# The gates of a recurrence as four quarter-array products on one Trainium2 core

## The chip, the cores and the metric

The kernel runs on one core of a Trainium2 chip. The metric is the device time of one execution in microseconds (us), and of several executions the median. The engines are named as the profile names them: PE (TensorE, the matrix engine; its weight loads are PEld), DVE (VectorE), ACT (ScalarE), POOL (GpSimd) and SP (SyncE, which here issues transfers).

## The reference

One inference step of one layer over 640 tokens of width 1024: 512 latent tokens and 128 context tokens. A mixer (RG-LRU recurrence beside gated linear attention) is followed by a routed mixture of 16 experts. What the change touches is the input of the recurrence. All arithmetic is float32.

```python
z = jnp.einsum('btd,de->bte', h, w_in)            # h: (640 tokens, 1024)
xl, yl, q, k, v, og, gdn = jnp.split(z, IN_SPLITS, axis=-1)
xc = centred_conv(xl, conv_w, conv_b)             # 4 taps, per channel
xb = xc.reshape(B, T, LRU_BLOCKS, LRU_BS)         # 8 blocks of 64 channels
lr = jnp.einsum('btnc,sncd->sbtnd', xb, lru_wr).reshape(2, B, T, LRU_W) + lru_br
li = jnp.einsum('btnc,sncd->sbtnd', xb, lru_wi).reshape(2, B, T, LRU_W) + lru_bi
h_f, sf_f = rglru_scan(xc, lr[0], li[0], ...)     # sigmoid gates, forward and reverse
```

The two gates `lr` and `li`, each for two directions `s`, are products with block-diagonal weights: a block maps 64 channels to 64 channels.

## The kernel before

Channels lie on the 128 partitions and tokens along the free axis, so the 512 recurrence channels are four tiles, `ch` 0 to 3, of 128 partitions by 640 columns, two blocks of 64 in each. A gate of one tile, one direction and one kind is called `lr{ch}{s}{w}` (`w` 0 for `lr`, 1 for `li`). The weights `lruw` hold the two blocks on the diagonal of a 128x128 matrix that is zero elsewhere, so that one gate is one product on the whole array: `wide` (L1220) writes 512 columns and then 128.

Every engine's program is written out by hand, and semaphores join them. PE's order near the change is: `xl0` to `xl2` (projections of the layer input, eight steps `k` each, two matmuls a step), `gates(0, 0)`, `gates(0, 1)`, `xl3`, `gates(1, 0)`, `gates(1, 1)`, two modulation products `ad4` and `ad5`, `gd` (input of the decays, L1340 to L1344), `k0`, `g0` to `g3`, two short transposes, `k1`, the gates of tiles 2 and 3, `q0`, `q1`.

A product goes to one of three PSUM slots in turn. The list `ring` names the products in slot order; before a product starts, PE waits until the product three places ahead of it in that list was taken out by ACT or DVE (`start`, L1201). ACT takes the products in the order of the list `order`, which also gives the values of the counter `product_ready` that others wait for.

Around the change the other engines do this:

- ACT takes `xl` tiles (`take_xl`, L953 and L954), the gates (`take_gates`, one Tanh of 128x640 each, L975), adds a shift to half of the layer input (`shift_rows`, L967 and L968), and later takes `k1` (L993).
- DVE convolves each `xl` tile (`convolve`, L1839 to L1845; the last instruction adds to `conv_ready`), multiplies gates and input (`gate_input`, L1852), and shifts the other half of the layer input (`shift_rows`, L1823 and L1824). Its order is `convolve(0)`, `(1)`, `(2)`, `gate_input(0)`, `convolve(3)`, `gate_input(1)`, `shift_rows`.
- `gd` on PE waits for both halves of `shift_rows`:

```python
            pe.wait_ge(gdw_in, 16)
            pe.wait_ge(hT_ready, 2)
            dst = start("gd")
```

- POOL does nothing between its first memsets and a memset that waits for `g3` (L751). In the last part of the kernel it gathers and scatters rows by indirect transfers on its own queue (L776 and after).
- SP issues all weight loads, most of them behind waits for `product_ready`.

Farther on, PE computes sums of 64-row products in the same way as the change does, for the attention state (L1415): 64x64 weights, 128 columns, with the row half `half` and the column half `hh` changing from one matmul to the next, and the two row halves in two PSUM banks.

Of the kernel before, what the change touches and what calls it, by code (L numbers as in the profile page):

```python
# [12 lines left out]
P = 128  # L13
# [7 lines left out]
def hybrid_step(nc, x_prompt, x_sample, state_lru, state_gla, c, c_ctx, ada_w, ada_b, norm1_g, w_in,  # L21
# [43 lines left out]
    with ctx:  # L65
# [37 lines left out]


# [213 lines left out]
        def gates_order(ch):  # L318
            return [(f"lr{ch}{s}{w}", "A") for s in range(2) for w in range(2)]
# [7 lines left out]
        order += gates_order(0) + [("xl3", "A")] + gates_order(1)  # L327
        order += adaln(4, 5) + [("gd", "A"), ("k0", "A")]
        order += [(f"g{g}", "A") for g in range(4)] + turned(4, 5) + [("k1", "A")] + gates_order(2) + gates_order(3)
        order += [("q0", "A"), ("q1", "A")] + adaln(6, 7)  # L330
# [17 lines left out]
        ring += [f"hh{NT - 1}"]  # L348
        place = {name: n for n, name in enumerate(ring)}
# [52 lines left out]
        lruw_in = sem("lruw_in")  # L402
        piece_in = [sem(f"piece_in{i}") for i in range(3)]
# [100 lines left out]
        ov = {n: sem("ov_" + n) for n in ("tok", "w", "gx", "xT", "xg", "hid", "silu", "act", "aT", "at", "y", "g2", "yg", "z", "sq", "root", "rec", "fin", "out", "made", "sel",  # L504
# [49 lines left out]
        def _(sp):  # L554
# [22 lines left out]
            for wn, src in enumerate((lru_wr, lru_wi)):  # L577
                for s in range(2):
                    blocks = src[0, s].rearrange("(c h) a b -> h a c b", h=2)
                    for half in range(2):  # L580
                        sp.dma_start(lruw[half * LB:(half + 1) * LB, wn, s, :, half * LB:(half + 1) * LB],
                                     blocks[half]).then_inc(lruw_in, 16)
# [125 lines left out]
        def _(pool):  # L708
# [40 lines left out]

            wait_taken(pool, "g3")  # L750
# [86 lines left out]
            with pool.If(n_over > 0):  # L837
# [5 lines left out]
                with pool.Fori(0, NOV) as i:  # L843
                    with pool.If(n_over > i):
                        pool.wait_ge(ov["tok"], i + 1)
# [5 lines left out]
                        pool.wait_ge(ov["fin"], i + 1)  # L851
# [14 lines left out]
        def _(act):  # L866
# [104 lines left out]
            def take_gates(ch):  # L971
                for s in range(2):
# [71 lines left out]
            take_gates(0)  # L1044
            take_xl(3)
            take_gates(1)
# [136 lines left out]
            with act.If(n_over > 0):  # L1183
                with act.Fori(0, NOV) as i:
                    with act.If(n_over > i):
                        act.wait_ge(ov["hid"], i + 1)
                        A(sact[:, 0, :], ms[:, 0, 0:DE], ACT.Silu).then_inc(ov["silu"], 1)
                        act.wait_ge(ov["z"], i + 1)
# [9 lines left out]
        def _(pe):  # L1198
            mm = nc.tensor.matmul

            def start(name):  # L1201
# [15 lines left out]
                if n >= RING:  # L1217
                    wait_taken(pe, ring[n - RING])
# [138 lines left out]
            for ch in (2, 3):  # L1357
                gates(ch, 0)
                gates(ch, 1)
# [1139 lines left out]
```

## Time and profile before

| | |
|---|---|
| median of 3 runs | 557.26 us (557.21 to 574.5) |
| profiled execution | 557.62 us |
| its span, first to last instruction | 555.9 us |
| mean granted TensorE clock | 0.976 |
| PE busy | 519.2 us, 93% of the span |
| DVE busy | 288.7 us, 52% |
| ACT busy | 194.8 us, 35% |
| POOL busy | 86.6 us, 16% |

The profiled execution's own time is 1.72 us over its span. PE is busy nearly throughout; its records are the ends of pipelined matmuls and overlap. A float32 matmul shows as two records, so a count of 16 is eight matmuls. In a timeline the bracket behind a row tells how long the engine idled before it and what ended that.

### The profile page before, as it was taken

Reading aid. Unit: us, or ns where it says so; the run is one execution under the profiler, and the core shown is the slowest. Engines: PE = TensorE matmul, PEld = TensorE weight load, DVE = VectorE, ACT = ScalarE, POOL = GpSimd, SP = SyncE. Lnnn points to the kernel's source line nnn. Section 1 sums busy time; section 2 is a strip of 40 time slices with the busy share of each in tenths; the row PEclk is TensorE's granted clock in tenths of the full one; section 3 lists DMA queues with packets and bytes.
Section 4 is the critical chain, followed back from the end, with each engine's and each line's share of the span. In section 5 each row is a group of like instructions: output and inputs, shape, how many; then the busy total and the mean of one; then the engine's idle time right before and its main releaser. Section 6 shows DMA issues by size and latency. Waiting matters only on the chain.

```text
span 555.9 us, 7675 instructions
## 1 busy us (share of the span) xinstructions
PE 519.2 (93%) x2934; PEld 258.7 (47%) x2934; DVE 288.7 (52%) x634; ACT 194.8 (35%) x362; POOL 86.6 (16%) x100
## 2 busy tenths in 40 slices
PE   3899999999999999999999999989999999999980
PEld 1445545554443656556654445455533554333320
DVE  4431753958620394411144645557656656666661
ACT  6422369994331221153342112221000153334450
POOL 4000000000440202000000000004022255442413
PEclk9999999999999999999999999977999999999995
DMA  8996737103770870350002493467989999999611
GB/s 322 387 287 201 234 109 270 38 1 103 276 278 25 248 263 1 89 199 0 1 1 94 175 380 146 162 251 273 403 323 378 415 409 412 398 382 396 217 57 70
DMA packets 62327, 120.52 MB, mean 217 GB/s; under 512 B 11649, under 2 KB 29394, under 8 KB 60626
## 3 DMA queue, kind: packets, MB, share of 16 engines
q1 hardware_dynamic: 54088, 104.23, 52.5%
q0 software_dynamic: 8064, 15.75, 7.8%
q8 instruction: 24, 0.39, 0.3%
q14 instruction: 13, 0.11, 0.1%
q10 hardware_dynamic: 138, 0.04, 0.0%
HBM read 112.36 MB, written 21.27 MB: 240 GB/s over the span
## 4 chain that ended last, share of the span: by engine, by line
PE 59%; DVE 3%; ACT 1%; DMA 1%; issue 1%; SPq 0%; POOL 0%; POOLq 0%; ACTq 0%; DVEq 0%
PE ps L1517 12%; PE ms L1622 11%; PE ps L1224 11%; PE ps L1656 5%; PE ms L1618 5%; PE ps L1652 3%; PE ps L1595 2%; PE ps L1571 2%; PE ps L1636 1%; DMA sg<-in_state_gla_dram 1%; PE ps L1450 1%; PE ps L1440 1%; PE ps L1394 1%; PE ps L1474 1%; PE ps L1415 1%
## 5 line engine op out<-in xcount | busy, mean ns | idle before, releaser
L1224 PE MATMUL ps<-r,wring 128*128 128x512 f32 (+1 forms) x512 | 143.5, 436 | 1.5 <-ACT mixT L1002 0.9
L1224 PEld LDWEIGHTS ps<-r,wring 128*128 128x128 f32 x512 | 78.9, 191 | 67.3 <-issue 66.3
L1517 PE MATMUL ps<-wring,mixT 128*128 128x512 f32 x160 | 73.2, 601 | 0.3 <-DVE mixT L2021 0.3
L1622 PE MATMUL ms<-wring,tmp 128*32 128x512 f32 x288 | 65.0, 594 | 0.0
L776 POOL DMA_INDIRECT mixT<-h_rows,slot_tok x13 | 17.2, 1322 | 178.3 <-DVE slot_tok L2184 169.2
L1517 PEld LDWEIGHTS ps<-wring,mixT 128*128 128x128 f32 x160 | 28.8, 190 | 30.0 <-issue 30.0
L1298 PE MATMUL ps<-wring,r 128*128 128x512 f32 x80 | 35.6, 598 | 0.5 <-issue 0.5
L1156 ACT ACTIVATE tmp<-ms 128x256 f32<-128x256 f32 x13 | 5.0, 383 | 76.5 <-PE ms L1622 47.8
L1167 ACT ACTIVATE tmp<-xres 128x512 f32<-128x512 f32 x20 | 12.6, 630 | 33.2 <-DVE xres L2371 33.2
L1298 PEld LDWEIGHTS ps<-wring,r 128*128 128x128 f32 x80 | 14.8, 190 | 19.9 <-issue 19.8
L2367 DVE TENSOR_TENSOR tmp<-ps,tmp 128x512 f32<-128x512 f32 x24 | 16.6, 691 | 13.4 <-PE ps L1656 8.8
L1622 PE MATMUL ms<-r,tmp 128*32 128x512 f32 x144 | 21.6, 594 | 0.4 <-DVE tmp L2238 0.4
L1622 PE MATMUL ms<-tmp 128*32 128x512 f32 x144 | 21.7, 594 | 0.0
L1622 PEld LDWEIGHTS ms<-wring,tmp 128*32 128x32 f32 x288 | 15.7, 110 | 12.5 <-issue 12.1
L2021 DVE TENSOR_TENSOR mixT<-mixT,gd 128x640 f32<-128x640 f32 x4 | 3.3, 825 | 34.5 <-ACT gd L1095 34.5
L1127 ACT ACTIVATE gd<-xres 128x512 f32<-128x512 f32 x10 | 6.3, 630 | 38.4 <-DVE xres L2061 38.4
L1224 PE MATMUL ps<-tmp 128*128 128x512 f32 (+1 forms) x64 | 18.1, 437 | 0.6 <-ACT tmp L975 0.5
L1656 PE MATMUL ps<-mixT,gd 128*32 128x512 f32 x72 | 18.1, 594 | 0.0
L1656 PE MATMUL ps<-wring,gd 128*32 128x512 f32 x96 | 18.1, 592 | 0.0
L794 POOL DMA_INDIRECT residual_rows<-xres,back_row x10 | 9.9, 987 | 51.3 <-DVE xres L2371 51.0
L2371 DVE TENSOR_TENSOR xres<-xres,tmp 128x512 f32<-128x512 f32 x24 | 16.6, 692 | 0.8
L2345 DVE COPY gd<-ps 128x256 f32<-128x256 f32 x13 | 5.5, 425 | 22.0 <-PE ps L1636 20.6
(392 smaller groups left out, 852.1 us busy)
## 6 DMA issues: line engine op xcount, KB each, us to landing
wring<-in_ada_w_dram SPq DMA_DIRECT2D x12, 2048.0 KB, 11.2
wring<-in_exp_w_dram SPq DMA_DIRECT2D x7, 2048.0 KB, 11.2
wring<-in_w_in_dram SPq DMA_DIRECT2D x16, 512.0 KB, 4.9
r<-in_exp_w_dram SPq DMA_DIRECT2D x4, 2048.0 KB, 13.7
wring<-in_exp_w_dram SPq DMA_DIRECT2D x8, 1024.0 KB, 6.9
tmp<-in_exp_w_dram SPq DMA_DIRECT2D x4, 2048.0 KB, 14.4
wring<-in_w_out_dram SPq DMA_DIRECT2D x2, 2048.0 KB, 12.3
vtok<-in_exp_w_dram SPq DMA_DIRECT2D x4, 1024.0 KB, 9.9
```

The source lines that it names most:

```text
L776: pool.indirect_dma_start(gx[:, b, :], None, h2_d[:, :], rows_at(slot_tok[:, e:e + 1]), bounds_check=N - 1, oob_is_err=False).then_inc(gx_ ...
L1167: A(sq[:, cols], xr[:, u % 3, cols], ACT.Square, accum_out=un[:, h, u:u + 1]).then_inc(z_sum, 1)
L1224: i = mm(d, lhsT, r, start=first, stop=last)
L1298: i = mm(dst[:, 0:512], hT[:, k, t * P:(t + 1) * P], w[:, k, :], start=(k == 0), stop=(k == KD - 1))
L1517: i = mm(product(f"mx{t}")[:, half * 512:(half + 1) * 512], mixT[:, k, t * P:(t + 1) * P], w[:, k, :], start=(k == 0), stop=(k == KD - 1))
L1571: mm(ps[:, 2, 0:3 * P], ident[:, :], sg0[:, 0:3, :].rearrange("p g v -> p (g v)"), start=True, stop=True, skip_group_check=True)
L1618: i = mm(ms[:, b, :], xgT[:, b, k, :], e13[load_slot[own]][:, k, :], start=(k == 0), stop=(k == KD - 1))
L1622: i = mm(ms[r:r + 32, b, :], xgT[:, b, k, r:r + 32], w[:, k, :], start=(k == 0), stop=(k == KD - 1), skip_group_check=True)
L1652: i = mm(ps[:, 2, cols], aT[:, b, k, :], e2_steps[load2_slot[own]][k][:, cols], start=(k == 0), stop=(k == DC - 1))
L1656: i = mm(ps[r:r + 32, 2, cols], aT[:, b, k, r:r + 32], w[:, cols], start=(k == 0), stop=(k == DC - 1), skip_group_check=True)
L2367: tt_(g, ps[:, 2, cols], g, ALU.mult).then_inc(y_taken, 1)
L2371: tt_(xr[:, u % 3, cols], xr[:, u % 3, cols], g, ALU.add).then_inc(z_half, 1)
```

## The change

It concerns the gates of the recurrence.

- **Four quarters.** The zero blocks are no longer multiplied. Each gate is two products of 64 rows by 64 columns of weights. For `w` 0 the two blocks stay on the diagonal quarters of the array, for `w` 1 SP loads them to the other two quarters (`at_rows`), so that a block's input comes from the other half of the partitions. The four matmuls of one tile and direction stand next to one another, first all four with 512 columns, then all four with 128. Both products of `w` 0 write one PSUM slot, on different halves of its partitions, and both of `w` 1 the next slot.
- **Exchanged copies.** The `w` 1 products read their input from a copy of the tile with its two halves of partitions exchanged (`xswap`). POOL makes it: for each tile it waits for `conv_ready` and issues two transfers of 64x640 from `xc`. The copies of tiles 0 and 1 lie in the convolution's input, those of tiles 2 and 3 in `q`, which is written only later. PE waits for the two transfers (`swapped`).
- **Order on PE.** `xl3` is cut into pieces of 3, 2, 2 and 1 steps that stand before the four gate calls of tiles 0 and 1. The gates of tiles 2 and 3 stand between the first three steps of `q0`, one step between two calls. `xl3` and `q0` keep their PSUM slot meanwhile (`hold`), so the gates go round in the other two.
- **Order on ACT.** The gates of `gates(1, 0)` are taken before `xl3` instead of after it.
- The semaphores of a path for overfull experts, which this input does not enter, are merged so that two are free.

```diff
--- before.py
+++ after.py
@@ -104,2 +104,4 @@
+        xswap = [xlp[:, 0, 0:N], xlp[:, 1, 0:N], q[:, 0, :], q[:, 1, :]]
         bcum = tmp[:, 12 * N:16 * N].rearrange("p (g n) -> p g n", g=4)
@@ -317,4 +319,4 @@
-        def gates_order(ch):
-            return [(f"lr{ch}{s}{w}", "A") for s in range(2) for w in range(2)]
+        def gates_order(ch, ss=range(2)):
+            return [(f"lr{ch}{s}{w}", "A") for s in ss for w in range(2)]
@@ -326,6 +328,6 @@
-        order += gates_order(0) + [("xl3", "A")] + gates_order(1)
+        order += gates_order(0) + gates_order(1, [0]) + [("xl3", "A")] + gates_order(1, [1])
         order += adaln(4, 5) + [("gd", "A"), ("k0", "A")]
-        order += [(f"g{g}", "A") for g in range(4)] + turned(4, 5) + [("k1", "A")] + gates_order(2) + gates_order(3)
-        order += [("q0", "A"), ("q1", "A")] + adaln(6, 7)
+        order += [(f"g{g}", "A") for g in range(4)] + turned(4, 5) + [("k1", "A")] + gates_order(2)
+        order += gates_order(3) + [("q0", "A"), ("q1", "A")] + adaln(6, 7)
         order += [("v0", "A")] + turned(6, 7) + [("v1", "A")] + adaln(8, 9)
@@ -348,2 +350,12 @@
         ring += [f"hh{NT - 1}"]
+        def hold(name, firsts):
+            ring.remove(name)
+            ring.insert(ring.index(firsts[0]), name)
+            for first in firsts[1:]:
+                ring.insert(ring.index(first), f"held:{name}")
+        hold("xl3", ["lr000", "lr010", "lr100", "lr110"])
+        hold("q0", ["lr210", "lr300", "lr310", "q1"])
         place = {name: n for n, name in enumerate(ring)}
@@ -402,2 +414,3 @@
         lruw_in = sem("lruw_in")
+        swapped = [sem(f"swapped{i}") for i in range(2)]
         piece_in = [sem(f"piece_in{i}") for i in range(3)]
...
@@ -580,3 +593,4 @@
                     for half in range(2):
-                        sp.dma_start(lruw[half * LB:(half + 1) * LB, wn, s, :, half * LB:(half + 1) * LB],
+                        at_rows = half if wn == 0 else 1 - half
+                        sp.dma_start(lruw[at_rows * LB:(at_rows + 1) * LB, wn, s, :, half * LB:(half + 1) * LB],
                                      blocks[half]).then_inc(lruw_in, 16)
@@ -749,2 +763,10 @@
+            for ch in range(LC):
+                pool.wait_ge(conv_ready, ch + 1)
+                if ch >= 2:
+                    pool.wait_ge(swapped[ch % 2], 32)
+                for half in range(2):
+                    pool.dma_start(xswap[ch][half * LB:(half + 1) * LB, :], xc[(1 - half) * LB:(2 - half) * LB, ch, :]) \
+                        .then_inc(swapped[ch % 2], 16)
             wait_taken(pool, "g3")
...
@@ -970,4 +992,4 @@
-            def take_gates(ch):
-                for s in range(2):
+            def take_gates(ch, ss=range(2)):
+                for s in ss:
                     for w, dst in enumerate((tau, ix)):
@@ -1044,4 +1066,5 @@
             take_gates(0)
+            take_gates(1, [0])
             take_xl(3)
-            take_gates(1)
+            take_gates(1, [1])
             shift_rows()
...
@@ -1217,3 +1240,3 @@
                 if n >= RING:
-                    wait_taken(pe, ring[n - RING])
+                    wait_taken(pe, ring[n - RING].split(":")[-1])
                 return product(name)
@@ -1289,4 +1312,14 @@
                 pe.wait_ge(conv_ready, ch + 1)
-                for w in range(2):
-                    wide(start(f"lr{ch}{s}{w}"), lruw[:, w, s, ch, :], xc[:, ch, :], True, True).then_inc(product_ready, 1)
+                pe.wait_ge(swapped[ch % 2], 32 * (ch // 2 + 1))
+                dsts = [start(f"lr{ch}{s}{w}") for w in range(2)]
+                srcs = [xc[:, ch, :], xswap[ch]]
+                for cols in (slice(0, NS), slice(NS, N)):
+                    for w in range(2):
+                        for half in range(2):
+                            outs_at = slice(half * LB, (half + 1) * LB)
+                            rows_at = outs_at if w == 0 else slice((1 - half) * LB, (2 - half) * LB)
+                            i = mm(dsts[w][outs_at, cols], lruw[rows_at, w, s, ch, outs_at], srcs[w][rows_at, cols],
+                                   start=True, stop=True, skip_group_check=True)
+                        if cols.stop == N:
+                            i.then_inc(product_ready, 1)
@@ -1331,6 +1364,9 @@
             pe.wait_ge(lruw_in, 16 * 8)
+            project("xl3", weights("xl"), 3 * P, range(0, 3))
             gates(0, 0)
+            project("xl3", weights("xl"), 3 * P, range(3, 5))
             gates(0, 1)
-            project("xl3", weights("xl"), 3 * P)
+            project("xl3", weights("xl"), 3 * P, range(5, 7))
             gates(1, 0)
+            project("xl3", weights("xl"), 3 * P, range(7, KD))
             gates(1, 1)
@@ -1356,7 +1392,11 @@
-            for ch in (2, 3):
-                gates(ch, 0)
-                gates(ch, 1)
+            gates(2, 0)
             wait_tile(pe, "qk", 0)
-            project("q0", weights("qk"), 0)
+            project("q0", weights("qk"), 0, range(0, 1))
+            gates(2, 1)
+            project("q0", weights("qk"), 0, range(1, 2))
+            gates(3, 0)
+            project("q0", weights("qk"), 0, range(2, 3))
+            gates(3, 1)
+            project("q0", weights("qk"), 0, range(3, KD))
             wait_tile(pe, "qk", 1)
...
```

PE, where `xl2` ends and tiles 0 and 1 follow. In the rows, `tmp` on the right holds `xc`, its copy and the gate weights, `r` the layer input and `wring` the weights of `xl`. Before:

```order
L1224 MATMUL ps<-tmp 128x512 [waits act_took,conv_ready,lruw_in]
L1224 MATMUL ps<-tmp 128x128
L1224 MATMUL ps<-tmp 128x512 [waits act_took]
L1224 MATMUL ps<-tmp 128x128
L1224 MATMUL ps<-tmp 128x512 [waits act_took,conv_ready]
L1224 MATMUL ps<-tmp 128x128
L1224 MATMUL ps<-tmp 128x512 [waits act_took]
L1224 MATMUL ps<-tmp 128x128
L1224 MATMUL ps<-r,wring 128x512 [waits act_took]
```

Now, at the same place:

```order
L1247 MATMUL ps<-r,wring 128x512 [waits act_took,lruw_in]
L1247 MATMUL ps<-r,wring 128x128
L1247 MATMUL ps<-r,wring 128x512
L1247 MATMUL ps<-r,wring 128x128
L1247 MATMUL ps<-r,wring 128x512
L1247 MATMUL ps<-r,wring 128x128
L1321 MATMUL ps<-tmp 64x512 [waits act_took,swapped0,conv_ready]
L1321 MATMUL ps<-tmp 64x512 x3
L1321 MATMUL ps<-tmp 64x128 x4
L1247 MATMUL ps<-r,wring 128x512 [waits act_took]
L1247 MATMUL ps<-r,wring 128x128
```

Three steps of `xl3` moved ahead of the first gates, the first gates wait for the exchanged copy, and each pair of gates is followed by the next piece of `xl3`.

ACT, from the last of the first gates to the shift of the layer input (L953 takes `xl3`, L975 the gates). Before:

```order
L975 ACTIVATE tmp<-ps,hb 128x640 [waits product_ready,lam_ready]
L975 ACTIVATE tmp<-ps,hb 128x640 [waits product_ready] x3
L953 ACTIVATE tmp<-ps,rt 128x8x64 [waits product_ready]
L954 ACTIVATE tmp<-ps,rt 128x128
L975 ACTIVATE tmp<-ps,hb 128x640 [waits product_ready] x4
L967 ACTIVATE r<-r,mod 128x512 [waits product_ready,shift_ready]
```

Now (L975 takes `xl3`, L997 the gates):

```order
L997 ACTIVATE tmp<-ps,hb 128x640 [waits product_ready,lam_ready]
L997 ACTIVATE tmp<-ps,hb 128x640 [waits product_ready] x5
L975 ACTIVATE tmp<-ps,rt 128x8x64 [waits product_ready]
L976 ACTIVATE tmp<-ps,rt 128x128
L997 ACTIVATE tmp<-ps,hb 128x640 [waits product_ready] x2
L989 ACTIVATE r<-r,mod 128x512 [waits product_ready,shift_ready]
```

Two gates moved from behind `xl3` to ahead of it.

PE, after `k1`, tiles 2 and 3 (`qk` holds their exchanged copies):

```order
L1321 MATMUL ps<-tmp 64x512 [waits dve_took,swapped0,conv_ready]
L1321 MATMUL ps<-tmp 64x512
L1321 MATMUL ps<-qk,tmp 64x512 x2
L1321 MATMUL ps<-tmp 64x128 x2
L1321 MATMUL ps<-qk,tmp 64x128 x2
L1247 MATMUL ps<-r,wring 128x512 [waits act_took,tile_in0]
L1247 MATMUL ps<-r,wring 128x128
L1321 MATMUL ps<-tmp 64x512 [waits act_took,swapped0,conv_ready]
```

Where eight gates stood in one piece ahead of `q0`, there now stand two, then one step of `q0`, then the next two, which wait for ACT to have taken the two before.

## Rows read from the trace of the kernel before

**Rows 1.** Page, part 1: busy time, share, instructions.

```profile
PE 519.2 (93%) x2934; PEld 258.7 (47%) x2934; DVE 288.7 (52%) x634; ACT 194.8 (35%) x362; POOL 86.6 (16%) x100
```

**Rows 2.** Timeline, PE: start us, length us, engine, line, what, [idle before].

```profile
59.66 4.49 PE L1224 MATMUL ps<-tmp 128*128 128x512 f32 x16
72.64 4.49 PE L1224 MATMUL ps<-tmp 128*128 128x512 f32 x16
77.06 3.64 PE L1241 MATMUL ps<-wring,cs 128*32 128x512 f32 x32
81.68 2.40 PE L1344 MATMUL ps<-r,wgd 128*32 128x512 f32 x32 [0.97 <-issue]
...
107.18 3.48 PE L1224 MATMUL ps<-tmp 128*128 128x512 f32 x12
111.20 5.67 PE L1224 MATMUL ps<-tmp 128*128 128x512 f32 x20 [0.54 <-ACT tmp L975]
116.71 17.47 PE L1224 MATMUL ps<-r,wring 128*128 128x512 f32 x64
```

**Rows 3.** Timeline, ACT.

```profile
73.43 0.36 ACT L954 ACTIVATE tmp<-ps,rt 128x128 f32<-128x128 f32 x1
...
81.19 0.39 ACT L968 ACTIVATE r<-r,mod 128x128 f32<-128x128 f32 x1
...
108.36 0.68 ACT L993 ACTIVATE qk<-ps 128x640 f32<-128x640 f32 x1
...
110.35 3.02 ACT L975 ACTIVATE tmp<-ps,hb 128x640 f32<-128x640 f32 x4
```

**Rows 4.** Timeline, DVE: ends of convolutions 0 and 1, start of convolution 3, end of shift.

```profile
57.94 0.34 DVE L1845 SCALAR_TENSOR_TENSOR tmp<-tmp,smT 128x128 f32<-128x128 f32 x1
...
61.64 0.35 DVE L1845 SCALAR_TENSOR_TENSOR tmp<-tmp,smT 128x128 f32<-128x128 f32 x1
...
73.82 0.63 DVE L1839 TENSOR_SCALAR tmp<-tmp,smT 128x664 f32<-128x664 f32 x1 [6.67 <-ACT tmp L954]
...
80.95 0.28 DVE L1824 TENSOR_SCALAR r<-r,mod 128x128 f32<-128x128 f32 x1
```

**Rows 5.** Groups of PE by form, 55 to 190 us: count | busy us, mean ns.

```profile
L1415 PE MATMUL ps<-vtok,tmp 64*64 64x128 f32 x40 | 1.6, 279 | 0.0
```

**Rows 6.** Chain of waits: start us, length us, what.

```profile
203.10 1.25 PE ps L1415 x40
```

**Rows 7.** Transfers issued by POOL at L776: from issue to landing.

```profile
DMA to landing us min/median/max: 4.5/8.5/10.8
```

**Rows 8.** Timeline, POOL: second indirect transfer of the first gathers.

```profile
380.32 0.99 POOL L776 DMA_INDIRECT mixT<-h_rows,slot_tok  x1 [0.31 <-issue]
```

**Rows 9.** Page, part 6: KB each, median us to landing.

```profile
mod_rows<-rows_t SPq DMA_DIRECT2D x1, 32.0 KB, 1.8
```

**Rows 10.** Windows: stretch, its us, busy of PE, PEld, DVE, ACT, POOL, then PEclk, DMA share, GB/s.

```profile
62.00:64.00 2.00, 2.00 (x9) 1.04 (x9) 1.81 (x3) 1.59 (x2) 0.00 (x0) 1.00 1.19 293
...
290.00:292.00 2.00, 1.12 (x5) 0.29 (x4) 1.90 (x7) 0.00 (x0) 0.00 (x0) 1.00 0.00 0
...
366.00:368.00 2.00, 1.01 (x8) 0.67 (x7) 1.56 (x3) 1.06 (x3) 0.00 (x0) 1.00 0.38 33
368.00:370.00 2.00, 1.24 (x11) 0.98 (x12) 1.50 (x3) 1.56 (x4) 0.00 (x0) 0.68 0.94 373
...
380.00:384.00 4.00, 4.00 (x14) 2.40 (x14) 2.72 (x9) 0.00 (x0) 2.98 (x4) 0.70 0.69 195
```

**Rows 11.** Timeline, PE, after the fall of the clock.

```profile
376.32 7.11 PE L1571 MATMUL ps<-sg,ident 128*128 128x384 f32 x12
```

**Rows 12.** Line L1571 alone: duration ns min/median/max.

```profile
L1571 PE MATMUL ps<-sg,ident x18: 486/847/987, 369.6 to 383.0; 128*128 128x384 f32 x18
```

**Rows 13.** Waits of SP's queue, 0 to 200 us: total, times, longest.

```profile
SPq L567 <- PE ps L1298: 25.1, 1, 25.1
```

More of the change, by code:

```diff
@@ L503, in hybrid_step @@
         moe_done = sem("moe_done")
-        ov = {n: sem("ov_" + n) for n in ("tok", "w", "gx", "xT", "xg", "hid", "silu", "act", "aT", "at", "y", "g2", "yg", "z", "sq", "root", "rec", "fin", "out", "made", "sel",
+        ov = {n: sem("ov_" + n) for n in ("tok", "w", "gx", "xT", "xg", "hid", "silu", "act", "aT", "at", "y", "z", "sq", "root", "fin", "out", "made", "sel",
                                            "tab")}
@@ L844, in _ @@
                     with pool.If(n_over > i):
-                        pool.wait_ge(ov["tok"], i + 1)
+                        pool.wait_ge(ov["tok"], 2 * i + 1)
                         pool.sem_inc(ov_turns, 1)
@@ L850, in _ @@
                                                 bounds_check=N - 1, oob_is_err=False).then_inc(ov["gx"], 16)
-                        pool.wait_ge(ov["fin"], i + 1)
+                        pool.wait_ge(ov["fin"], 2 * i + 2)
                         pool.sem_inc(ov_turns, 1)
@@ L1187, in _ @@
                         A(sact[:, 0, :], ms[:, 0, 0:DE], ACT.Silu).then_inc(ov["silu"], 1)
-                        act.wait_ge(ov["z"], i + 1)
+                        act.wait_ge(ov["z"], 2 * i + 2)
                         A(sq[:, :], xr[:, 0, :], ACT.Square, accum_out=un[:, 0, 0:1]).then_inc(ov["sq"], 1)
@@ L2450, in _ @@
                         V.tensor_copy(ov_idx[:, 0:1], slot_tok[:, bass.ds(i + NE, 1)]).then_inc(ov["tok"], 1)
-                        dve.wait_ge(ov["tok"], i + 1)
-                        stt(g2, rows[1][3], ov_num[:, 1:2], rows[0][3], ALU.mult, ALU.add).then_inc(ov["g2"], 1)
+                        dve.wait_ge(ov["tok"], 2 * i + 1)
+                        stt(g2, rows[1][3], ov_num[:, 1:2], rows[0][3], ALU.mult, ALU.add).then_inc(ov["tok"], 1)
                         dve.wait_ge(ov["xT"], i + 1)
@@ L2458, in _ @@
                         V.tensor_copy(aT[:, 0, :, :].rearrange("p k n -> p (k n)"), ps[:, 1, 0:DE]).then_inc(ov["at"], 1)
-                        dve.wait_ge(ov["g2"], i + 1)
+                        dve.wait_ge(ov["tok"], 2 * i + 2)
                         dve.wait_ge(ov["y"], i + 1)
-                        tt_(g2, ps[:, 2, :], g2, ALU.mult).then_inc(ov["yg"], 1)
-                        dve.wait_ge(ov["yg"], i + 1)
+                        tt_(g2, ps[:, 2, :], g2, ALU.mult).then_inc(ov["z"], 1)
+                        dve.wait_ge(ov["z"], 2 * i + 1)
                         dve.wait_ge(ov["gx"], (i + 1) * 32)
@@ L2465, in _ @@
                         dve.wait_ge(ov["root"], i + 1)
-                        V.reciprocal(un[:, 4, 0:1], un[:, 3, 0:1]).then_inc(ov["rec"], 1)
-                        dve.wait_ge(ov["rec"], i + 1)
+                        V.reciprocal(un[:, 4, 0:1], un[:, 3, 0:1]).then_inc(ov["fin"], 1)
+                        dve.wait_ge(ov["fin"], 2 * i + 1)
                         stt(ob[:, 0, :], xr[:, 0, :], un[:, 4, 0:1], fing, ALU.mult, ALU.mult).then_inc(ov["fin"], 1)
```

## The prediction

> **What bounds the kernel now.** I read the page's busy times first: PE is busy 93% of the span, ACT 35%, POOL 16% [rows 1]. Then PE's timeline over the stretch that changes, 59.66 to 134 us: PE runs row on row, with two idle brackets, 0.97 us ahead of `gd` and 0.54 us between the late gates [rows 2]. So time taken off PE here counts, as long as nothing else becomes due first. The two brackets say what is near. For `gd`, the shift of the layer input ended at 80.95 + 0.28 = 81.23 us on DVE [rows 4] and at 81.19 + 0.39 = 81.58 on ACT [rows 3]; `gd` began at 81.68 [rows 2]. For the late gates it is ACT's Tanh. Later transfers are no bound of their own: SP's longest wait, 25.1 us, is for PE [rows 13], so a shift of PE shifts the loads too, and a gain or loss at `q1` is carried to the end.
>
> **The price of a pair.** One direction of one tile (two gates) takes 4.49 / 2 = 2.25 us now [rows 2]. What four quarters do is seen at L1415: 40 records, thus 20 matmuls of 64x64 by 128 columns, last 1.25 us in the chain [rows 5, 6]. A full-array step of 640 columns takes 17.47 / 16 = 1.09 us [rows 2], so 128 columns take 0.22 us, and 20 in a row would take 4.4 us; 1.25 is 5.7 of them, near the 5 that four at a time need. So four quarters do run together there, with some 0.16 us lost around. A pair is then one step of 640 columns with this loss: 1.09 + 0.16 = 1.25 us, 1.0 less than now. Eight pairs: **8 us off PE**, if nothing else came due. That is the most this change can bring, under 2% of 557.26 (11.1 us), which is about what a measurement of this kernel can tell from no change.
>
> **Tiles 0 and 1.** The exchanged copy is new. Tile 0's convolution ends at 57.94 + 0.34 = 58.28 us [rows 4]. POOL then issues two transfers; the pitch of its queue is 0.99 + 0.31 = 1.30 us [rows 8], so the second starts at 59.6. Landing: POOL's transfers of 512 KB take 4.5 us at least, 8.5 in the median [rows 7]; the fastest small transfer took 1.8 [rows 9]. One transfer is 164 KB, but the transfer engines are full just then (share 1.19 at 62 to 64 us [rows 10]), so I take 4.5: 64.1 us (bounds 61.4 and 68.1). The Trainium skill (DMA: Bandwidth & Descriptors, section on the anatomy of a SWDGE DMA) gives 2.0 us plus bytes over 436 KB per us for such a transfer, by which I estimate 2.4 us, a landing at 62.0 and a sum 0.9 us lower; no row here shows a direct transfer of POOL's.
>
> PE meanwhile has three steps of `xl3`, to 59.66 + 3 x 1.09 = 62.9. It waits s = 1.2 us. The pieces and three pairs bring the end of `xl3` to 59.66 + 8 x 1.09 + 3 x 1.25 + s = 72.1 + s; now it is 72.64 [rows 2]. The third pair ends 1.09 us earlier, at 71.0 + s, and ACT takes its two gates first, at 3.02 / 4 = 0.755 us each [rows 3]. So ACT turns to `xl3` at 72.55 + s, takes the same 0.95 us as now (till 73.43 + 0.36 = 73.79 [rows 3]), and is done at 73.5 + s = 74.7. DVE's third convolution starts the moment ACT is done (73.82 [rows 4]) and runs with the gate products and the shift, with no idle, to 81.23. It is therefore 0.9 us later: 82.15. ACT's shift comes earlier than DVE's. **`gd` starts at about 82.25 instead of 81.68, 0.6 later** (bounds: -0.3 at s = 0, +4.6 at 68.1). The 4 us that the four early pairs save are not gained; they become a wait. PE starts the fourth pair when both Tanh are done (72.6 + s), adds 1.25 and the modulation's 3.64 [rows 2], and stands still from 78.7 to 82.25, **3.5 us**.
>
> **The clock.** Such a stop has a price of its own. At 366 to 370 us PE was busy 1.01 and 1.24 us of two 2 us windows, and the granted clock fell (0.68 over the second) to its lower level, 1.2 GHz; at 290 to 292 it was busy 1.12 and the clock stayed at 1.00 [rows 10]. 3.5 us with nothing at all is more idle than the 1.75 and the 0.88 there, so I expect a fall. How long: after it, steady work began at 376.32 [rows 11], and the mean clock of 0.70 over 380 to 384 [rows 10] puts the return at 382.4, 6.1 us later. At the low level L1571's median is 847 ns, its fastest at the full one 486 [rows 12]: 43% of the time is lost, 43% of 6.1 = 2.6 us. Bounds: 0, and 43% of 13.7 us (368.7 to 382.4) = 5.9. I take **+2.6**.
>
> **Tiles 2 and 3.** `k1` still leaves ACT at 108.36 + 0.68 = 109.04, and Tanh starts at 110.35 [rows 3]; both lie behind PE's `gd` and move with it, so I work in the times of now. First pair 107.18 to 108.43; the step of `q0` needs the slot of `k1`: 109.04 to 110.13; the second pair needs both Tanh: 110.35 + 1.51 = 111.86 to 113.11. From here each pair waits for the last one's two Tanh while one step of 1.09 fills in, 0.4 us short: pairs at 114.62 and 117.38, the last ends at 118.63, five steps of `q0` follow to 124.1. Now `q0` ends at 116.71 + 17.47 / 2 = 125.45. So 1.4 is left of the 4.5 us that these pairs save (9.53 less 4 x 1.25); ACT holds the rest. But PE idles 2.3 of 3.4 us before the second pair. If the clock falls here as well, pairs take 2.5 and steps 2.2 us for about 6 us, which makes it +1.4 instead. Between the two I take **0**. ACT's and DVE's work behind these gates starts up to 3 us later; it hides behind `q0` and `q1`, which keep PE till 134, and would cost those 3 us without them. POOL's next work waits for `g3`, far behind its last copy; nothing on SP's queue is moved.
>
> **Sum.** +0.6 + 2.6 + 0 = +3.2 us. The profiled execution took 557.62 us (1.72 more than its span), 0.36 over the median; put on the median, 557.26 + 3.2 = **560.5 us**: no change that can be told, rather slower than faster.
>
> **Rivals.**
> - *The clock stays up* in both stops. +0.6 - 1.4 = -0.8: **556.5** (555.6 with the copy in time). For it: 290 to 292 us. Against it: the stop is four times the 0.88 us there.
> - *The copy is late*, by the median of 8.5 us: s = 5.2, 4.0 us on top, **564.5** with the clock's fall. For it: full transfer engines at 62 us. Against: a third of the bytes.
> - *The quarters don't run together.* At L1415 each row half writes a bank of its own; here the two halves of one gate write one bank. If they excluded each other, a pair would take three passes, 3.3 us, or four, 4.4. With pair p, `gd` shifts by 0.6 + 3 (p - 1.25), PE's stop shrinks and the clock stays, and the late part takes 4p + 8.74 against 18.27: in all 7p - 12.7. At 3.3 that is +10.4, **567.7**; at 4.4 +18, **575**. It is a loss above p = 1.8 and over 2% above 3.4. For it: no row shows two row halves in one bank. Against: the halves write different partitions. The Trainium skill (TensorEngine Tiling (Array Packing), Gotcha 1: PSUM Pressure) says that different row tiles cannot access one PSUM bank at the same time; by that rule it would be these times.
> - *DVE doesn't hold `gd`*, and the early pairs count: `gd` 3 us earlier, **554 or less**. Against it: rows 4 leave DVE no gap.
>
> **How the numbers follow.** Chances: the forecast with at least one fall of the clock 0.58 (own range 558.8 to 563.5, from no loss or 1.4 either way in the late part), clock up 0.27, late copy 0.07, quarters apart 0.06, DVE not holding 0.02. From 555.5 to 565.5 lie nearly all of the first two and half of the third, over 8 in 10. Faster by over 2% would need more than the 8 us there are: 0.01. Slower by over 2%: p above 3.4 or a very late copy, 0.05. Within: 0.94.
>
> **What would show it.** In the profile after: four 64x512 rows that start together and a pair of 1.25 us (else the third rival); an idle bracket ahead of the first pair (the copy); a bracket of 3.5 us ahead of `gd` with DVE's shift ending just before it; a granted clock under 1.00 between 79 and 90 us, perhaps again at 112; ACT's Tanh ending PE's waits among tiles 2 and 3. The forecast is wrong if `gd` starts at 81 us or sooner, if the clock stays at 1.00, or if a pair is over 1.8 us.

## The result and the profile after

The changed kernel takes **562.09 us** in the median of 6 runs (560.54 to 564.0), the kernel before 557.24 us beside it; the ratio is 1.0081 with a 95% interval of 1.0065 to 1.0098. One run of the kernel before, 574.5 us, was in a slower state and doesn't count in the ratio. The changed kernel is slower by 4.85 us, which is within 2%. The profiled execution is the slowest of the six, 564.0 us with a span of 562.3. Its mean granted clock is 0.973; the other five show 0.979 each, so it holds more time at the lower clock than they do.

PE's part of the page after, against [rows 1]:

```profile
PE 514.9 (92%) x2998; PEld 252.9 (45%) x2998; DVE 288.8 (51%) x634; ACT 194.3 (35%) x362; POOL 92.4 (16%) x108
```

PE's busy time fell by 4.3 us, and the span grew by 6.4 (562.3 less 555.9): PE is idle for 10.7 us more than before. PE's timeline after, to be read beside [rows 2], shows where. A gate call is one row `L1321` with x16 in the early part; a step of a projection is `L1247` with x4.

```profile
65.77 1.31 PE L1321 MATMUL ps<-tmp 64*64 64x512 f32 x16 [3.18 <-DVE tmp L1885]
67.00 2.43 PE L1247 MATMUL ps<-r,wring 128*128 128x512 f32 x8
69.36 1.31 PE L1321 MATMUL ps<-tmp 64*64 64x512 f32 x16
...
75.92 1.31 PE L1321 MATMUL ps<-tmp 64*64 64x512 f32 x16 [0.38 <-ACT tmp L997]
77.16 3.64 PE L1264 MATMUL ps<-wring,cs 128*32 128x512 f32 x32
84.16 3.89 PE L1380 MATMUL ps<-r,wgd 128*32 128x512 f32 x32 [3.35 <-issue]
...
111.15 0.65 PE L1321 MATMUL ps<-tmp 64*64 64x512 f32 x2
111.17 0.65 PE L1321 MATMUL ps<-qk,tmp 64*64 64x512 f32 x2
111.63 0.60 PE L1321 MATMUL ps<-tmp 64*64 64x512 f32 x2
111.65 0.60 PE L1321 MATMUL ps<-qk,tmp 64*64 64x512 f32 x2
...
113.28 1.32 PE L1247 MATMUL ps<-r,wring 128*128 128x512 f32 x4 [0.82 <-ACT qk L1015]
116.07 1.12 PE L1321 MATMUL ps<-tmp 64*64 64x512 f32 x2 [1.47 <-ACT tmp L997]
...
118.41 2.50 PE L1247 MATMUL ps<-r,wring 128*128 128x512 f32 x4
...
144.09 7.10 PE L1331 MATMUL ps<-wring,r 128*128 128x512 f32 x16 [0.38 <-issue]
```

In the first row the bracket names DVE's L1885, the releaser that came last by the profile. PE's program waits there for convolution 0, which was long done, and for the exchanged copy; that it is the copy is shown by the run without copies below. The last row is `v0`, the first product behind the changed stretch. Before, the same product stood here on the same timeline:

```profile
138.20 7.11 PE L1298 MATMUL ps<-wring,r 128*128 128x512 f32 x16 [0.45 <-issue]
```

Executions start up to 1.8 us apart, so I count from the start of the last instruction of convolution 0 on DVE, 57.94 before [rows 4] and 57.44 after; nothing ahead of it changed. The expectations below count from the start of the stage `x`, 8.0 us earlier. `gd` begins at 23.74 before and 26.72 after, **3.0 us later**; `v0` at 80.26 and 86.65, **6.4 later**, as much as the two profiled executions differ (564.0 less 557.62). From `v0` to the end of the span it is 417.7 us before and 418.2 after. So the stretch up to `v0` holds the whole difference between these two executions. The 6.4 us are 3.0 ahead of `gd`, 1.5 in `gd` itself (3.89 instead of 2.40 us), 0.1 in the product behind it, and 1.8 in the late part.

The granted clock over that stretch, in the windows view (busy of PE, PEld, DVE, ACT, POOL, then PEclk, DMA share, GB/s):

```profile
82.00:84.00 2.00, 0.00 (x0) 0.00 (x0) 2.00 (x8) 2.00 (x5) 0.00 (x0) 1.00 0.98 352
84.00:86.00 2.00, 1.84 (x20) 1.10 (x24) 0.06 (x1) 2.00 (x4) 0.00 (x0) 0.72 1.06 356
86.00:88.00 2.00, 2.00 (x17) 0.67 (x9) 0.00 (x0) 0.55 (x1) 0.00 (x0) 0.50 1.01 265
...
114.00:116.00 2.00, 0.59 (x3) 0.19 (x1) 2.00 (x2) 1.91 (x3) 0.00 (x0) 0.90 0.21 63
116.00:118.00 2.00, 1.93 (x12) 0.81 (x16) 1.97 (x3) 0.00 (x0) 0.00 (x0) 0.50 0.00 0
```

PE stands still for 3.35 us ahead of `gd`, and the clock falls to 1.2 GHz just as `gd` runs, for 3.4 us (the next window, 88 to 90 us, is at 0.93). It falls again among the last gates, for 6.8 us, and a step there takes 2.50 us instead of 1.35. The clocks of the six runs, 0.973 here and 0.979 in the others, would fit a late fall in this execution alone: 0.006 of 562 us is 3.4 us of full clock, or 6.8 us at half. But the mean doesn't say where a fall lies, and the other five have no trace, so that stays a guess.

`gd` waits for both halves of the shift of the layer input. DVE's ends last, at 83.77 + 0.28 = 84.05; ACT's was done at 82.34:

```profile
83.77 0.28 DVE L1864 TENSOR_SCALAR r<-r,mod 128x128 f32<-128x128 f32 x1
```

```profile
81.95 0.39 ACT L990 ACTIVATE r<-r,mod 128x128 f32<-128x128 f32 x1
```

And the copies on POOL's queue (58.10 is tile 0's pair, 66.24 tile 2's), with the time from issue to landing of the issues in 58 to 62 us and of those in 66 to 70 us:

```profile
58.10 1.31 POOL L769 DMA_DIRECT2D tmp<-tmp  x2 [51.15 <-DVE tmp L1885]
...
66.24 1.03 POOL L769 DMA_DIRECT2D qk<-tmp  x2 [3.36 <-DMA tmp<-tmp]
```

```profile
DMA to landing us min/median/max: 6.3/6.4/6.8
...
DMA to landing us min/median/max: 3.2/3.9/4.5
```

Convolution 0 was done at 57.79, the first gate started at 65.77, 8 us later. More than half of that passes before anything moves: by the DMA view the copies' queue has no packet before 62.5 us, though the first copy was issued at 58.10.

### The profile page after: what moved, and what is told of

It reads as the page before. It is cut to its first block, busy times and chain, and to the rows that moved or that the text cites. A ratio compares the mean times of both kernels' runs of the same rounds, so it can differ in the third digit from the quotient of the medians.

```text
span 562.3 us, 7822 instructions
## 1 busy us (share of the span) xinstructions
PE 514.9 (92%) x2998; PEld 252.9 (45%) x2998; DVE 288.8 (51%) x634; ACT 194.3 (35%) x362; POOL 92.4 (16%) x108
## 4 chain that ended last, share of the span: by engine, by line
PE 57%; DVE 3%; DMA 1%; ACT 1%; issue 1%; SPq 1%; POOL 0%; POOLq 0%; ACTq 0%; DVEq 0%
PE ps L1557 12%; PE ms L1662 12%; PE ps L1247 11%; PE ps L1696 5%; PE ms L1658 5%; PE ps L1692 2%; PE ps L1635 2%; PE ps L1676 1%; PE ps L1490 1%; PE ps L1480 1%; DMA mixT<-h_rows,slot_tok 1%; PE ps L1434 1%; PE ps L1514 1%; PE ps L1455 1%; PE ps L1611 1%
## 5 line engine op out<-in xcount | busy, mean ns | idle before, releaser
L1247 PE MATMUL ps<-r,wring 128*128 128x512 f32 (+1 forms) x512 | 146.2, 441 | 2.3 <-ACT mixT L1024 0.9
L1247 PEld LDWEIGHTS ps<-r,wring 128*128 128x128 f32 x512 | 79.9, 192 | 70.2 <-issue 69.2
L1662 PE MATMUL ms<-wring,tmp 128*32 128x512 f32 x288 | 66.5, 600 | 0.0
L1662 PE MATMUL ms<-r,tmp 128*32 128x512 f32 x144 | 23.1, 629 | 0.4 <-DVE tmp L2278 0.4
L997 ACT ACTIVATE tmp<-ps,hb 128x640 f32<-128x640 f32 x16 | 11.8, 790 | 18.7 <-PE ps L1321 18.7
L1321 PE MATMUL ps<-tmp 64*64 64x512 f32 (+1 forms) x96 | 12.3, 484 | 5.4 <-DVE tmp L1885 3.2
L1635 PE MATMUL ps<-ident,mixT 128*128 128x128 f32 x104 | 14.8, 285 | 2.6 <-DMA mixT<-h_rows,slot_tok 2.6
```

Of the source, the lines that this page charges most:

```text
L997: A(dst[:, 2 * (ch % 2) + s, :], ready(f"lr{ch}{s}{w}")[:, 0:N], ACT.Tanh, bias=hb[:, b:b + 1], scale=0.5) \
L1247: i = mm(d, lhsT, r, start=first, stop=last)
L1321: i = mm(dsts[w][outs_at, cols], lruw[rows_at, w, s, ch, outs_at], srcs[w][rows_at, cols], start=True, stop=True, skip_group_check=True)
L1635: i = nc.tensor.transpose(ps[:, 0, k * P:(k + 1) * P], step_of(gx[:, u % 3, :], k), ident[:, :])
L1662: i = mm(ms[r:r + 32, b, :], xgT[:, b, k, r:r + 32], w[:, k, :], start=(k == 0), stop=(k == KD - 1), skip_group_check=True)
```

## The experiments

All are edits of the changed kernel. The kernel before took 557.33 us beside the runs e1 to e4, 557.41 beside the others. The last column has the starts of `gd` and `v0` in the one execution of each that was profiled.

| kernel | median us (range) | ratio to before, 95% interval | `gd`, `v0` from convolution 0 |
|---|---|---|---|
| changed | 562.09 (560.54 to 564.0) | 1.0081 [1.0065, 1.0098] | 26.72, 86.65 |
| e2_filled_stops | 559.35 (557.17 to 562.39) | 1.0038 [1.0019, 1.0058] | 29.79, 85.42 |
| e3_shift_first | 559.49 (557.03 to 561.4) | 1.0040 [1.0022, 1.0059] | 24.68, 80.30 |
| e4_whole_array | 560.23 (559.6 to 562.14) | 1.0064 [1.0045, 1.0083] | 25.57, 82.96 |
| e5_old_order | 569.45 (567.79 to 570.15) | 1.0210 [1.0187, 1.0232] | 31.99, 92.60 |
| e6_copies_by_act | 561.81 (558.59 to 563.11) | 1.0071 [1.0046, 1.0096] | 27.99, 85.30 |
| b1_early | 553.93 (553.3 to 554.25) | 0.9941 [0.9928, 0.9953] | 20.18, 76.16 |
| b2_late | 560.71 (557.87 to 562.94) | 1.0065 [1.0040, 1.0091] | 26.58, 81.40 |
| b3_both | 552.10 (551.73 to 552.58) | 0.9907 [0.9889, 0.9925] | 20.19, 74.47 |
| b4_both_whole | 557.10 (556.03 to 558.11) | 0.9997 [0.9986, 1.0008] | 23.36, 79.00 |

### Without the copies

The `w` 1 gates read the tile itself instead of its exchanged copy. Their values are other ones, which sends tokens into the path for overfull experts; so only the time up to `v0` is compared, not the total (652.1 us).

```diff
-            for ch in range(LC):
+            for ch in range(0):
                 pool.wait_ge(conv_ready, ch + 1)
...
-                pe.wait_ge(swapped[ch % 2], 32 * (ch // 2 + 1))
...
-                srcs = [xc[:, ch, :], xswap[ch]]
+                srcs = [xc[:, ch, :], xc[:, ch, :]]
```

> The changed kernel without the exchanged copies: POOL issues none, PE waits for none, and the products of w 1 read xc itself, so they multiply the wrong half of the channels (this part of the result is left out). Theory 'the copy': its late landing stops PE for 3.2 us ahead of the first gates, that reaches gd undiminished through ACT and DVE, so without it gd starts 3 us earlier and the time falls from 562.1 to about 559 (558 to 560), with the stop ahead of gd still about 3.4 us. Rival 'the clock': the 3.2 us are hidden behind DVE's other work and the loss is the two falls of the clock; then the time stays at 561.5 to 562.5.

`gd` on PE's timeline:

```profile
80.52 4.06 PE L1379 MATMUL ps<-r,wgd 128*32 128x512 f32 x32 [3.36 <-issue]
```

The stop at the copies is gone (`v0` stands at 80.77), and `gd` stands at 23.47, 3.25 us earlier than in the changed kernel and 0.3 ahead of before. So the copy's 3.18 us reach `gd` one for one. But the stop ahead of `gd` is as long as with the copies, and the clock falls there too: it doesn't come from the copies but from the order of PE and DVE.

### The copies on ACT's queue

```diff
-            for ch in range(LC):
+            for ch in range(0):
                 pool.wait_ge(conv_ready, ch + 1)
...
+            def exchange(ch):
+                act.wait_ge(conv_ready, ch + 1)
...
+                    act.dma_start(xswap[ch][half * LB:(half + 1) * LB, :], xc[(1 - half) * LB:(2 - half) * LB, ch, :]) \
+                        .then_inc(swapped[ch % 2], 16)
...
             take_xl(1)
+            exchange(0)
             take_xl(2)
+            exchange(1)
...
```

> The changed kernel with the exchanged copies issued from ACT's queue instead of POOL's, at the same places of their inputs. Theory 'full engines': the copies land late because the transfer engines are full of weights around 60 us; from another queue they land as late, the stop ahead of the first gates stays at 2.5 to 3.5 us and the time at 561 to 562.5. Rival 'POOL's queue': it is the way of POOL's transfers from issue to first packet (4.5 us for the first copy); from ACT's queue the copy lands within 4 us, the stop falls under 1 us, gd starts 2 to 3 us earlier and the time is 559 to 560.

The transfers of tiles 0 and 1, and PE's first gate call:

```profile
tmp<-tmp ACTq DMA_DIRECT2D x4, 160.0 KB, 6.6
```

```profile
65.85 2.41 PE L1333 MATMUL ps<-tmp 64*64 64x512 f32 x16 [2.82 <-DVE tmp L1897]
```

6.6 us to landing, as from POOL's queue (6.6 in the median of the four). From this queue too the first packet starts only at 62.6 us, for an issue at 58.26. So the queue isn't the cause. What goes with the time is how busy the transfer engines are: the share is 1.07 to 1.19 while the early copies wait, and tile 2's, issued in the changed kernel at 66.24 just before the share drops (0.46 at 68 to 70 us), land in 3.2 to 4.5 us. Tile 3's, issued there at 80.51 with the share at 0.83 to 1.06, take 6.6 to 7.2 us again. No run empties the transfer engines at 60 us, so that their load is the cause is argued, not shown. In this profile the clock fell after the copies' stop as well as at `gd`.

### DVE's shift ahead of its third convolution

```diff
             gate_input(0)
+            shift_rows()
             convolve(3)
             gate_input(1)
-            shift_rows()
             recur(0)
```

> The changed kernel with one thing moved on DVE: the shift of the layer input stands ahead of the last convolution and the second gate product, not behind them. Theory 'DVE holds gd': the shift is then ready before ACT's half, which ended 1.7 us ahead of DVE's, so gd starts 1.7 us earlier, PE's stop ahead of it shrinks from 3.35 to about 1.6 us, and the clock may stay up there (another 1.5): 559 to 560.5. Rival 'something else holds gd': gd starts where it did, and the time stays at 562.

```profile
81.79 2.40 PE L1380 MATMUL ps<-r,wgd 128*32 128x512 f32 x32 [1.64 <-issue]
```

`gd` comes 2.0 us earlier, the stop halves to 1.64 us, the clock stays at 1.00 and `gd` takes its 2.40 us: DVE's place in line was what held `gd`. The stop that is left ends on ACT's half of the shift (81.69). In this profile the clock doesn't fall before 367 us, and `v0` is where it was before (80.30 against 80.26). It shows the late part at full clock: from `gd` to `v0` 55.62 us against 56.52 before, a gain of 0.9. The twelve runs spread over 4.4 us. The median, 559.49, is 2.6 us under the changed kernel's.

### The stops filled with products whose result nobody reads

Four products of 512 columns ahead of `gd` and three among the last gates; they only keep PE busy.

```diff
...
+            fill([512] * 4)
             pe.wait_ge(gdw_in, 16)
...
+            fill([448])
             project("q0", weights("qk"), 0, range(0, 1))
+            fill([512, 384])
             gates(2, 1)
```

> The changed kernel with PE kept at work in the stops ahead of gd and ahead of the second late pair: four idle matmuls of 512 columns behind ad5, one of 448 columns behind the first late pair and two of 512 and 384 behind the first step of q0, all into a PSUM bank that is free then. Theory 'the copy and the clock': the granted clock stays at 1.00 from 80 to 125 us, gd takes 2.4 us instead of 3.9 and the late pairs 1.3 instead of 2.5, so 1.5 and about 2 us come back: 558.5 (557.5 to 560). Rival 'the copy alone': the falls of the clock cost nothing, since ACT and DVE set the pace there; then the time stays at 562 or gets worse by the part of the fill that sticks out, up to 0.3 us.

```profile
65.83 2.41 PE L1321 MATMUL ps<-tmp 64*64 64x512 f32 x16 [2.98 <-DVE tmp L1895]
...
87.49 2.40 PE L1388 MATMUL ps<-r,wgd 128*32 128x512 f32 x32
```

```profile
66.00:68.00 2.00, 2.00 (x16) 0.68 (x15) 0.00 (x0) 0.00 (x0) 1.03 (x2) 0.50 1.19 261
```

The clock stays up at `gd` and among the last gates, where it had fallen; instead it fell behind the copies' stop, which this edit leaves alone, and the first gates took 2.41 us. The profiled execution took 561.78 us, 2.4 over the median of the twelve. That median is 2.7 us under the changed kernel's, with the stops as long as before, so I put the 2.7 us down to the clock and not to the waits. The twelve fit this: the five with a mean granted clock of 0.979, the profiled one among them, took 560.6 to 562.4 us, the seven with 0.981 to 0.984 took 557.2 to 559.6. Only the profiled one shows where its clock fell.

### Whole-array gates in the new order

```diff
-                        at_rows = half if wn == 0 else 1 - half
+                        at_rows = half
...
+                for w in range(2):
+                    wide(dsts[w], lruw[:, w, s, ch, :], xc[:, ch, :], True, True).then_inc(product_ready, 1)
```

> The changed kernel's order with the gates of before: block-diagonal weights on the whole array, two matmuls a gate, no exchanged copies. Theory: a pair takes 2.25 us instead of 1.25, but nothing waits for a copy; xl3 ends 0.9 us earlier than in the changed kernel (74.6), the stop ahead of gd shrinks to 2.4 us, the late part ends 1.5 to 3 us later than with quarters at the full clock; in all 560.5 to 562.5, so the quarters gain next to nothing in this order and the order costs as much as the copies. Rival 'the order is good and the copies are all that is wrong': 557 or less.

```profile
62.46 2.33 PE L1247 MATMUL ps<-tmp 128*128 128x512 f32 x8
64.63 2.33 PE L1247 MATMUL ps<-r,wring 128*128 128x512 f32 x8
66.79 2.33 PE L1247 MATMUL ps<-tmp 128*128 128x512 f32 x8
...
83.05 2.40 PE L1371 MATMUL ps<-r,wgd 128*32 128x512 f32 x32 [2.66 <-issue]
```

Without a single quarter product or copy the order alone loses 2.9 us to before (560.23, 0.3 under the expected range): `gd` is 1.8 later behind a stop of 2.66, and the late part 0.9 longer. So the quarters with their copies add 1.9 us to that. The same rows give what a pair saves: two steps and a pair take 4.33 us here (62.46 to 66.79), 3.59 in the changed kernel (65.77 to 69.36), 0.74 less and not 1.0.

### Quarters and copies in the order of before

```diff
-            project("xl3", weights("xl"), 3 * P, range(0, 3))
             gates(0, 0)
-            project("xl3", weights("xl"), 3 * P, range(3, 5))
             gates(0, 1)
...
+            project("xl3", weights("xl"), 3 * P)
...
```

> Quarter products and exchanged copies in the order of before: gates (0, 0) and (0, 1) ahead of xl3, the gates of tiles 2 and 3 in one piece ahead of q0, ACT's order of before. Theory 'the copy': nothing covers it now, so PE stops some 6.5 us ahead of the first gates, xl3 ends at about 77 instead of 75.5, gd starts 1.5 us later than in the changed kernel, and a stop that long lets the clock fall, which costs another 1.5 to 3: 563.5 to 567. Rival 'the new order is what costs': 560 or less.

```profile
66.87 2.41 PE L1318 MATMUL ps<-tmp 64*64 64x512 f32 x16 [6.17 <-DVE tmp L1875]
...
120.39 0.65 PE L1318 MATMUL ps<-tmp 64*64 64x512 f32 x2 [2.70 <-ACT tmp L995]
```

569.45, 2.4 us over the end of the expected range. The three steps of `xl3` did cover half of the copy: without them PE waits 6.17 us. But `gd` came 5.3 us later than in the changed kernel, not 1.5. What I had too small is the clock: it fell at both places, each time for 10.2 us (half at 64 to 72 us and at 122 to 130), longer than either fall of the changed kernel in this stretch. And a pair that stands right behind another waits for ACT: 1.02 us among the early ones, 2.70, 0.95 and 0.96 among the late.

### Another order, with quarters and whole

`xl3` stands ahead of all gates, so that the copies travel under it; DVE shifts all eight parts of the layer input right after `xl3`, ahead of its other work; steps of the modulation stand between the gates of tile 1, and two steps of `q0` ahead of each late call. The second kernel is the same with whole-array gates and no copies.

```diff
-            project("xl3", weights("xl"), 3 * P, range(0, 3))
+            project("xl3", weights("xl"), 3 * P)
             gates(0, 0)
...
             gates(0, 1)
+            modulation(4)
             gates(1, 0)
+            modulation(5)
             gates(1, 1)
...
-                for k in range(1, KD, 2):
+                for k in range(KD):
...
             convolve(2)
+            shift_rows()
+            convolve(3)
             gate_input(0)
-            convolve(3)
             gate_input(1)
-            shift_rows()
```

> Quarter products in another order. Early part: all of xl3 first (it covers the copy), then the pairs of tiles 0 and 1 with ad4 and ad5 between them; DVE shifts all eight parts of the layer input as soon as xl3 is done, ahead of its last convolution, ACT none. Late part: two steps of q0 ahead of each of the four pairs, q0 taken between them. Theory: no stop ahead of the first gates, gd starts about 3.7 us earlier than before the change instead of 3 later, the late part takes 13.8 us instead of 18.3, the clock stays up: 549 to 551.5. Rival 'ACT takes the gates too slowly for quarters to pay': 555 or more.

> The same order with the gates of before: whole array, two matmuls a gate, no copies. Theory: each pair takes 1 us more and nothing hides it, eight pairs: 6.5 to 8 us slower than with quarters in this order, 556 to 558.5, about the kernel before. Rival 'the order alone brings the gain': within 2 us of the quarters.

PE's timeline of the first:

```profile
53.77 14.88 PE L1246 MATMUL ps<-r,wring 128*128 128x512 f32 x55
68.58 1.31 PE L1320 MATMUL ps<-tmp 64*64 64x512 f32 x16
70.86 1.31 PE L1320 MATMUL ps<-tmp 64*64 64x512 f32 x16 [0.97 <-ACT tmp L996]
...
77.04 1.31 PE L1320 MATMUL ps<-tmp 64*64 64x512 f32 x16
78.28 2.40 PE L1377 MATMUL ps<-r,wgd 128*32 128x512 f32 x32
```

No stop at the copies, none ahead of `gd`, which stands at 20.19, 3.6 us before its old place. The copies take as long as ever (6.5 us in the median of all eight), those of tile 0 now under `xl3`. The clock stays at 1.00 up to 369 us, and the five runs lie within 0.85 us. It is **552.1 us, a ratio of 0.9907 [0.9889, 0.9925]**, the fastest here, though 0.6 us over the expected range: the late part takes 15.1 us (104.62 to 119.68), not 13.8. The twin with whole gates is at 557.1, no different from before. So in this order the quarters bring 5.0 us (6.5 to 8 expected), and the order by itself nothing that the medians can tell (its profiled execution, the fastest of the twelve, has `v0` 1.3 us earlier than before). Of the 8 us that the pairs were to save, 2.3 stand as new waits: 0.97 ahead of the second pair and 0.64 ahead of a late one for ACT, 0.68 for a slot that DVE frees. The twin has only the last of them, 0.22 long; the whole gates' own length covers ACT. And among the steps of `q0` a pair saves 0.7 us, not 1.0: two steps and a pair take 3.60 us here (112.49 to 116.09), 4.32 in the twin:

```profile
112.63 2.33 PE L1246 MATMUL ps<-tmp 128*128 128x512 f32 x8
...
116.95 2.33 PE L1246 MATMUL ps<-tmp 128*128 128x512 f32 x8
```

### Its two halves

> The early half of the better order alone (the third slice of x first, steps of two other windows between the gates, all eight parts of the shift right after the slice), with the last gates as in the changed kernel. If the early order holds all of the gain: the gate projection starts 28.2 us after the start of the stage x as in b3_both, the first values 88 to 89 us after it, and 554.5 to 556.5 us in all, some 3 to 4 us more than b3_both's 552.1 us, which is what the late order is worth. Rival: the late order is worth nothing beyond the stops' own time, then 552.5 to 554 us.

> The late half alone (a query step ahead of each of the last two pairs), with the early part as in the changed kernel. Early stops as in the changed kernel (about 3 us at the copies, 3.4 us ahead of the gate projection), which starts 34 to 36 us after the start of the stage x; the late part some 3 us shorter than in the kernel before. 557.5 to 560.5 us. Rival: a fall of the clock in the early part takes it all, then over 561 us.

In the early half alone, PE waits 0.80, 1.71 and twice 0.37 us in its late part (the second of them here):

```profile
108.91 0.65 PE L1319 MATMUL ps<-tmp 64*64 64x512 f32 x2 [1.71 <-ACT tmp L996]
```

It comes to 553.93, 1.8 us over the two halves together, below what I expected and inside the rival's range: the late order is worth its stops' own time (3.25 us here, 1.32 with both, 1.9 between), and no fall of the clock. `v0` stands 84.2 us behind the start of the stage `x`, where I expected 88 to 89. The late half alone, 560.71, keeps the copies' stop and the one ahead of `gd`, with the clock's fall:

```profile
83.68 4.07 PE L1381 MATMUL ps<-r,wgd 128*32 128x512 f32 x32 [3.35 <-issue]
```

Its late part is 3.4 us shorter than before from the end of that fall on; the early stops take more than that. It is 0.2 us over my range and under the rival's 561. The early part decides this change.

## Why the prediction was right, and where its steps were not

The forecast was no change that can be told, rather slower: 560.5, and it came to 562.09, by a stop ahead of `gd` with a fall of the clock as forecast. The signs of being wrong that it named did not show: `gd` didn't start at 81 us or sooner, the clock didn't stay up, and a pair is no longer than 1.8 us. But the sum of +3.2 was made of terms of which three were off, partly against each other, so that it came within 1.6 us of the result is in part luck.

- **The pair.** 1.25 us predicted; the timeline has 65.77 to 67.00, 1.23. All four quarters run at once: at 111.15 and 111.17 us the two halves of both gates start, and the next records, the second ones of the same products, 0.48 us later. The two row halves of one gate write one PSUM bank, and no third or fourth pass appears. By the rule of the Trainium skill (TensorEngine Tiling (Array Packing), Gotcha 1: PSUM Pressure) a pair would have taken three passes or four; halves that write different partitions of one bank do not follow it in this trace, and the measurement decides. The rival of quarters apart is out. What a pair saves was put too high: 1.0 us each, 8 in all, where a pair between steps saves some 0.74 (e4_whole_array). The steps behind a quarter pair take longer: two of them 2.36 us (67.00 to 69.36), behind whole gates 2.16.
- **The copy: mis-sized.** A landing after 4.5 us was the best time of transfers elsewhere [rows 7]; it took 6.3 to 6.8. The wait s became 3.18 us instead of 1.2, all of which reached `gd` (e1_no_exchange). I had read the full transfer engines in [rows 10] and still took the lower end, because the copy has a third of the bytes; the size did not help, as over 4 us passed before the first packet. POOL's pitch was the other way too long: 1.31 us for both issues, where 1.30 was put for each [rows 8]. The estimate of 2.4 us from the Trainium skill (DMA: Bandwidth & Descriptors, the anatomy of a SWDGE DMA) lies farther off; even the shortest copy of the changed kernel, 3.2 us, is over it.
- **`gd`: +0.6 predicted, +3.0 measured.** 2.0 of the 2.4 between them are the copy. The rest is in PE's changes between gates and projection: two steps and a pair take 3.59 us (65.77 to 69.36) where I added 2 x 1.09 + 1.25 = 3.43, three times before `xl3` ends. (The lower bound of this term, -0.3 at s = 0, is a slip: the forecast's own steps give 82.25 - 1.2 = 81.05, 0.6 earlier than before.) That DVE's shift, not ACT's, holds `gd` was right (84.05 against 82.34, and e3_shift_first moved it), and so was the stop: 3.5 us predicted, 3.35 measured. It doesn't depend on the copy.
- **The clock at `gd`: +2.6 predicted, +1.6 measured.** It fell where it should. But it came back after 3.4 us, not after the 6.1 that I took from the fall at 368 us [rows 10, 11]; 43% of 3.4 is 1.5, as `gd` shows.
- **The late part: 0 predicted, between -1.4 and +1.4.** In the profiled execution the clock fell there too, and it cost 1.8. Five other profiles with the late order of the changed kernel show no fall there. Of the four of them with quarters, three gain 0.9 (e1_no_exchange, e3_shift_first, e6_copies_by_act) and b1_early 0.5. Both ends exist; the value between them is no execution's. With -0.9 instead of 1.8 the terms give 3.0 + 1.6 - 0.9 = 3.7, 557.62 + 3.7 = 561.3 us, 0.8 under the median of the six.

So the terms missed by +2.4, -1.0 and -0.9 or +1.8. The term that counts is the copy's landing. The forecast's own range, 558.8 to 563.5, isn't added up term by term; its sum with 1.4 either way gives 559.1 to 561.9, and the result lies just outside that. The late-copy rival (564.5) had the right mechanism at 8.5 us; the truth lay half way to it.

What stays open is which stop drops the clock. The stop of 3.35 us ahead of `gd` did so in all four profiles that have it. Stops of 2.8 to 3.2 us at the copies did so in two profiles of five, with the longest of them, 3.18, among those that did not; one of 2.66 ahead of `gd` (e4_whole_array) did not either. The short stops among the last gates did so in one of six. Kernels with such stops spread more in these runs: 3.5 us over the six of the changed kernel, 0.85 over the five of b3_both; that the falls are what spreads them is an inference.

## What to carry to other kernels

Work taken off the busiest engine is a gain only as far as the next dependency is early enough: here the same eight pairs brought -5 us or +2 by the order around them, and the order was to be read from the profile (a transfer needs its full landing time under other work, and the engine whose result PE waits for next should do that result first). Price a small transfer by what the transfer engines carry at that moment, not by its bytes or its queue. And count a stop of PE of some 3 us at more than its length: here it also halved the clock behind it, in some profiles and not in others.

## What the runs showed of the hardware

- A copy of 160 KB within SBUF took 6.3 to 7.6 us to land from POOL's queue while the transfer engines were full (share 1.07 to 1.19), 6.3 to 6.9 from ACT's, and 3.2 to 4.5 us as that load ended. Over 4 us of the long landings passed before the first packet.
- Falls of the clock lasted 3.4, 6.8 or 10.2 us in the changed stretch, against 13.7 at 368 us in the kernel before, and cost 1.5 to 1.7 us at `gd`, where they lasted 3.4 (`gd` 3.89 to 4.07 us instead of 2.40). Near 370 to 390 us a longer fall did not go with a longer time: the clock was at half for 13.7 us in the kernel before and for 6.8 (3.4 twice) in the changed one, and from `v0` to the end they take 417.7 and 418.2 us.
- Two products of 64 rows wrote different partitions of one PSUM bank at the same time; four quarter products of 512 columns started within 0.02 us.
- Two full-array steps behind a pair of quarter products took 2.36 us, behind a pair of whole products 2.16 (e4_whole_array, 64.63 to 66.79): going to quarters and back cost PE some 0.2 us.
